# Gate units placed between input-stage steps, a two-level recurrence, and expert rows through DRAM

**Trace summary.** The page is one execution under the profiler, slowest core; times in us unless marked ns, Lnnn a source line. Parts: engine busy times, 40 slices in busy tenths (PEclk is TensorE's granted clock), DMA queues, the critical chain, the costliest instruction groups (busy, mean ns, idle before and its releaser), DMA issues.

```text
span 2525.6 us, 30375 instructions
## 1 busy us (share of the span) xinstructions
PE 2178.9 (86%) x11239; PEld 1751.9 (69%) x11239; DVE 1614.9 (64%) x1900; ACT 1161.9 (46%) x1134; POOL 283.1 (11%) x604
## 2 busy tenths in 40 slices
PE   4989966686999999589747569999999999999997
PEld 1657746575777877558546458888888888888885
DVE  3473365245355445564443468888888888888887
ACT  2223241324222222323413327777777777777775
POOL 2005830011000000004840100000000000000000
PEclk9979997897999999789867769999999999999998
DMA  8555201353322222267014439999999999999993
GB/s 265 194 206 204 92 1 45 111 179 82 103 67 85 99 85 99 71 213 240 28 30 140 167 111 364 336 365 335 362 336 363 335 371 328 371 327 371 328 372 121
DMA packets 247896, 524.32 MB, mean 208 GB/s; under 512 B 13352, under 2 KB 66432, under 8 KB 247808
## 3 DMA queue, kind: packets, MB, share of 16 engines
q1 hardware_dynamic: 231968, 487.69, 54.3%
q0 software_dynamic: 6736, 20.72, 2.8%
q10 hardware_dynamic: 9104, 14.72, 1.7%
HBM read 505.75 MB, written 13.14 MB: 205 GB/s over the span
## 4 chain that ended last, share of the span: by engine, by line
PE 69%; DVE 11%; ACT 5%; POOL 5%; issue 4%; DMA 4%; SPq 2%; DVEq 0%; ACTq 0%; POOLq 0%
PE bank L451 59%; DMA raw<-in_w_mod 2%; ACT split L1032 2%; PE bank L483 2%; SPq L2203 2%; PE bank L880 1%; DVE split L1412 1%; POOL recur_tmp L2111 1%; POOL ssm_state L2113 1%; POOL recur_tmp L2108 1%; POOL recur_tmp L2109 1%; PE bank L713 1%; PE bank L909 1%; DVE block_in_f L1890 1%; DVE norm_tmp L1579 1%
## 5 line engine op out<-in xcount | busy, mean ns | idle before, releaser
L1412 DVE TENSOR_TENSOR split<-raw,split 128x2048 fp32r<-128x2048 f32 x221 | 506.0, 2296 | 357.2 <-ACT split L1032 357.0
L451 PE MATMUL bank<-split,block_in 128*128 128x512 f32 x2688 | 639.0, 394 | 8.2 <-DVE block_in L1417 8.2
L451 PEld LDWEIGHTS bank<-split,block_in 128*128 128x128 f32 x2688 | 502.0, 188 | 118.0 <-issue 14.7
L1032 ACT ACTIVATE split<-raw 128x2048 fp32r<-128x2048 f32 x221 | 423.1, 1915 | 246.7 <-PE bank L451 239.0
L451 PE MATMUL bank<-HT,split 128*128 128x512 f32 (+1 forms) x1824 | 382.7, 372 | 7.4 <-DVE HT L1417 3.7
L451 PEld LDWEIGHTS bank<-HT,split 128*128 128x128 f32 x1824 | 322.1, 192 | 65.7 <-DVE HT L1417 4.1
L451 PE MATMUL bank<-split,block_hidden 128*128 128x512 f32 x1344 | 314.7, 390 | 0.0
L451 PEld LDWEIGHTS bank<-split,block_hidden 128*128 128x128 f32 x1344 | 251.7, 188 | 51.9
L451 PE MATMUL bank<-split,HT 128*128 128x512 f32 (+1 forms) x816 | 177.7, 380 | 30.1 <-DVE HT L1417 25.2
L451 PEld LDWEIGHTS bank<-split,HT 128*128 128x128 f32 x816 | 146.5, 200 | 63.3 <-DVE HT L1417 26.2
L451 PE MATMUL bank<-split,hidden 128*128 128x512 f32 x528 | 130.8, 406 | 16.2 <-DVE YA L1867 15.4
(11 more groups left out here) (330 smaller groups left out, 2363.2 us busy)
## 6 DMA issues: line engine op xcount, KB each, us to landing
raw<-in_w_exp_up SPq DMA_DIRECT2D x56, 1024.0 KB, 5.6
raw<-in_w_mod SPq DMA_DIRECT2D x48, 1024.0 KB, 6.6
raw<-in_w_exp_down SPq DMA_DIRECT2D x48, 1024.0 KB, 5.9
raw<-in_w_exp_gate SPq DMA_DIRECT2D x40, 1024.0 KB, 5.8
raw<-in_w_in SPq DMA_DIRECT2D x26, 1024.0 KB, 5.1
exp_small<-in_w_exp_gate SPq DMA_DIRECT2D x24, 1024.0 KB, 6.4
exp_tok<-in_w_exp_gate SPq DMA_DIRECT2D x24, 1024.0 KB, 5.8
exp_x<-in_w_exp_up SPq DMA_DIRECT2D x24, 1024.0 KB, 7.2
```

Source lines behind the costliest of these rows:

```text
L451: ins = nc.tensor.matmul(outp, lhs(x, w), rhs(x, w), start=start and j == 0, stop=stop and j == 2)
L1032: nc.scalar.activation(split[:, slot, 0, :], src, ACT.Copy).then_inc(w_round, 1)
L1412: V_.tensor_tensor(split[:, slot, 1, :], src, split[:, slot, 0, :].bitcast(F), ALU.subtract).then_inc(w_split, 1)
```

**Timings so far.**

| what | value |
|---|---|
| median of 3 executions | 2527.07 us (2525.0 to 2529.9) |
| profiled execution, its own time | 2528.34 us |
| its span | 2525.6 us |
| PE, DVE, ACT, POOL busy | 2178.9, 1614.9, 1161.9, 283.1 us |
| chain that ended last, by engine | PE 69%, DVE 11%, ACT 5%, POOL 5%, issue 4%, DMA 4% |
| layer 1, 1102 to 1164 us (input stage) | DMA share 0.76 at 271 GB/s, granted clock 0.83 |
| layer 1, 1164 to 1210 us (gate units) | PE busy 46.00 of 46.00 us |
| layer 1, 1210 to 1265 us (attention) | PE busy 37.35 us, POOL busy 47.56 us |
| period of the expert loop, from the chain of waits | 126.0 us, 8 turns, first product at 1493.3 us |
| last product of the loop ends; end of the span | 2493.2 us; 2525.6 us |
| highest GB/s in a fortieth of the span (63.1 us), in the loop | 372 |

**Computes.**

```python
p = h @ w_in            # columns: q, k, v, u (SSM input), g_attn (1024), g_ssm (1024)

def _diag_scan(u, a_bar, b_bar, s0, reverse):
    bu = jnp.einsum('blgh,gph->blgp', u.astype(jnp.complex64), b_bar)
    a = jnp.broadcast_to(a_bar, (1, L) + a_bar.shape)
    a_cum, s = lax.associative_scan(_scan_combine, (a, bu), reverse=reverse, axis=1)
    ...

m = jax.nn.sigmoid(g_attn) * (o_attn @ w_pa) + jax.nn.sigmoid(g_ssm) * (y_ssm @ w_pb)

top_v, top_i = lax.top_k(logits, TOP_K)          # 2 of 8 experts for each latent token
top_w = jax.nn.softmax(top_v, axis=-1)
gates = jnp.sum(one_hot(top_i, N_EXPERTS) * top_w[..., None], axis=-2)
for e in range(N_EXPERTS):
    y = y + gates[:, e:e + 1] * _swiglu(hf, wg[e], wu[e], wd[e])
```

**Modification.** Three things are changed. In each layer the first four gate units are no longer after the SSM input stage but in it, half a unit in each of its eight steps, on other PSUM banks. The recurrence on GpSimd runs on two levels: seven steps inside all eight groups of eight chunks at once (128x512), seven steps of 128x64 over the groups' ends, and seven steps of 128x448 that add the carried state; it first computes powers 1 to 8 of the chunk factor. In the expert layer each token's row is stored to its two rows in DRAM by indirect DMA, each block reads its rows from there and transposes them, each block's output is stored to DRAM, and after the loop the two output rows of each token are fetched by indirect DMA and summed with their gates. Only the first block's rows are still gathered by matmuls. The DRAM rows are filled once beforehand (7.3 MB, DRAM to DRAM).

```diff
-            if i == 2:
-                mods(16 * (l + 1), 16 * (l + 2))
+            if i in (2, 3, 4):
+                m0 = 16 * (l + 1)
+                mods(m0 + (0, 4, 10)[i - 2], m0 + (4, 10, 16)[i - 2])
             rows(("gate", l, i), w, 0, 8, 1280 + 256 * i, 256)
...
+        AP8 = sb("chunk_powers", [P, 8, 3, G], F, r_ot + 8192)
+        RW8 = sb("scan_tmp", [P, 2, 2, G, 8], F, r_ot + 8192 + 3072)
...
+        XB = sb("block_rows", [P, D], F, r_qk + 8192)
+        YG = [sb(f"token_out{t}", [P, 2, D], F, (r_ot + 8192, r_uy)[t]) for t in range(2)]
...
+        hrows = nc.dram_tensor("block_in_rows", [MAXB + 2, P, D], F).ap()
+        yrows = nc.dram_tensor("block_out_rows", [MAXB + 1, P, D], F).ap()
...
+            def gate_half(l, i, f):
+
+                c0 = 0 if l == 0 else CTX
+                w = unit(("gate", l, i))
+                key = ("gate", l, i, f)
+                banks.begin(pe, key, 6 + f)
+                for k in range(KT):
+                    ins = mm3(bank(6 + f)[:, 0:N - c0], lambda x, q: w[q][:, k, f * P:(f + 1) * P],
+                              lambda x, q: HT[:, x, k, c0:N], k == 0, k == KT - 1)
+                if f == 0:
+                    banks.end(ins, key)
+                else:
+                    banks.end_unit(ins, key, U[("gate", l, i)])
...
-                for i in range(8):
-                    if i == 1:
+                for i in range(4, 8):
...
+                        gate_half(l, q // 2, q % 2)
...
-            def gather(name, i=None):
-
-                pe.wait_ge(pick_ready, 1 if i is None else i + 2)
+            def pick_rows():
+
+                pe.wait_ge(pick_ready, 1)
                 for half in range(2):
                     b = 3 - half
-                    banks.begin(pe, (name, half), b, i, MOE_USES[b])
+                    banks.begin(pe, ("ga0", half), b, None, MOE_USES[b])
                     for k in range(4):
                         for t in range(2):
                             kk = 4 * half + k
                             ins = nc.tensor.matmul(bank(b)[:, k * P:(k + 1) * P], YA[:, 2 + t, kk * P:(kk + 1) * P],
                                                    PICK[:, t, :], start=t == 0, stop=t == 1)
-                    banks.end(ins, (name, half), 0 if i is None else MOE_FULLS[b])
-
-            def scatter(name, i, done):
-
-                for nb in range(2):
-                    banks.released(pe, ("ye0", nb), done)
-                for t in range(2):
-                    for nb in range(2):
-                        b = (5, 7, 2, 3)[2 * t + nb]
-                        banks.begin(pe, (name, t, nb), b, i, MOE_USES[b])
-                        ins = nc.tensor.matmul(bank(b)[:, :], PUT[:, t, :], YE[:, nb * 512:(nb + 1) * 512],
-                                               start=True, stop=True)
-                        banks.end(ins, (name, t, nb), MOE_FULLS[b])
+                    banks.end(ins, ("ga0", half), 0)
+
+            def turn_rows(i):
+
+                pe.wait_ge(xb_landed, 16 * (i + 1))
+                for half in range(2):
+                    b = 3 - half
+                    banks.begin(pe, ("ga", half), b, i, MOE_USES[b])
+                    for k in range(4):
+                        kk = 4 * half + k
+                        ins = nc.tensor.transpose(bank(b)[:, k * P:(k + 1) * P], XB[:, kk * P:(kk + 1) * P], EYE)
+                    banks.end(ins, ("ga", half), MOE_FULLS[b])
...
-                    if c == 0:
-                        scatter("back", i, i)
-                    if c == 2:
-
-                        pe.wait_ge(gated_ready, i + 1)
-                        banks.begin(pe, "put", 2, i, MOE_USES[2])
-                        for t in range(2):
-                            ins = nc.tensor.transpose(bank(2)[:, t * P:(t + 1) * P], PICKG[:, t, :], EYE)
-                        banks.end(ins, "put", MOE_FULLS[2])
                     if c > 0:
                         turn_hidden(c - 1)
                     product("u", c)
                     if c > 0:
                         down(c - 1)
                 turn_hidden(NEC - 1)
-                gather("ga", i)
+                turn_rows(i)
...
+                pick_rows()
                 for nb in (1, 0):
                     banks.begin(pe, ("ye0", nb), nb, None, MOE_USES[nb])
-                    ins = nc.tensor.matmul(bank(nb)[:, :], PUT[:, 0, :], YA[:, 2, nb * 512:(nb + 1) * 512],
+                    ins = nc.tensor.matmul(bank(nb)[:, :], PICK[:, 0, :], YA[:, 2, nb * 512:(nb + 1) * 512],
                                            start=True, stop=True)
                 banks.end(ins, ("ye0", 0), MOE_FULLS[0])
-                gather("ga0")
...
+                    if q in (2, 4, 7):
+                        round_to(U[("gate", l, q // 2 + 1)])
+                    if q >= 1:
+                        gate_out((q - 1) // 2, (q - 1) % 2)
...
+                    if t == toks(l)[0]:
+                        act.wait_ge(scan_done, l + 1)
...
+                    for nb in range(2):
+                        banks.released(act, ("ye0", nb), done)
+                    act.dma_start(yrows[bass.ds(done, 1)].rearrange("b p d -> (b p) d"), YE[:, :]).then_inc(x_stored, 16)
...
-                            banks.wait(act, "put", i)
-                            banks.release(nc.scalar.activation(PUT[:, :, :].rearrange("p a b -> p (a b)"),
-                                                               banks_t[2][:, 0:2 * P], ACT.Copy), "put")
+                            act.wait_ge(h_scattered, 64)
+                            act.dma_start(XB[:, :], hrows[bass.ds(i + 2, 1)].rearrange("b p d -> (b p) d")).then_inc(xb_landed, 16)
...
+                    act.wait_ge(h_filled, 16 * 9)
...
+                    act.wait_ge(x_stored, 16 * (blocks + 2))
+                    act.nop().then_inc(y_all, 1)
...
-                    if c == 0:
-                        add_block("back", i)
-                    if c == 1:
-                        picks(PICKG, i, gated_ready, gates=True)
-                        picks(PICK, i + 1, pick_ready)
...
+                first_block()
                 plan()
...
+                dve.wait_ge(ld_tab, 16)
                 banks.wait(dve, "rank")
                 rank = banks_t[1][:, 0:3 * NE].rearrange("p (t e) -> p t e", t=3)
-                s8 = SLOT[:, :, 0:NE]
-
-                chain(V_.tensor_scalar(s8, rank[:, 0:2, :], 1.0, None, ALU.add))
-                chain(V_.tensor_tensor(s8, s8, SEL[:, :, :], ALU.mult))
-                chain(V_.tensor_scalar(s8, s8, -1.0, None, ALU.add))
-                banks.release(V_.tensor_scalar(OV[:, 0, :], rank[:, 2, :], float(P) + 0.5, None, ALU.is_gt), "rank")
+                banks.release(V_.tensor_copy(RANK[:, :, :], rank), "rank")
                 banks.released(dve, "rank")
+                chain(V_.scalar_tensor_tensor(SLOT0[:, :], RANK[:, 0:2, 0], 1.0, SEL[:, :, 0], ALU.add, ALU.mult))
+                chain(V_.tensor_scalar(SLOT0[:, :], SLOT0[:, :], -1.0, None, ALU.add))
+                for t in range(2):
+                    ins = V_.tensor_scalar(PICK[:, t, :], TAB[:, 1, :], SLOT0[:, t:t + 1], None, ALU.is_equal)
+                ins.then_inc(pick_ready, 1)
...
+            def destinations():
...
+                V_.tensor_copy(DESTI[:, :, :], DEST[:, :, :]).then_inc(dest_ready, 1)
...
-                    dve.wait_ge(ld_tab, 16)
-                    picks(PICK, 0, pick_ready)
                     block_in("ga0")
...
+                    destinations()
...
-                    add_block("back_last", blocks - 1)
                     for t in range(2):
-                        for nb in range(2):
-                            banks.released(dve, ("back_last", t, nb), blocks - 1)
+                        dve.wait_ge(yg_landed[t], 32)
+                        chain(V_.tensor_scalar(YA[:, t, :], YG[t][:, 0, :], RW[:, t, 6:7], None, ALU.mult))
+                        V_.scalar_tensor_tensor(YA[:, t, :], YG[t][:, 1, :], RW[:, t, 7:8], YA[:, t, :], ALU.mult, ALU.add)\
+                            .then_inc(summed, 1)
+                    dve.wait_ge(summed, 2)
...
+                for k in (1, 2, 4):
+                    m0, m1 = (flat[:, x * 512:x * 512 + k * 2 * G].rearrange("p (k r g) -> p k r g", k=k, r=2) for x in range(2))
+                    re = AP8[:, k - 1:k, 0:1, :].broadcast_to([P, k, 2, G])
+                    im = AP8[:, k - 1:k, 1:3, :].broadcast_to([P, k, 2, G])
+                    nc.gpsimd.tensor_tensor(m0, re, AP8[:, 0:k, 0:3:2, :], ALU.mult).then_inc(pool_step, 1)
+                    nc.gpsimd.tensor_tensor(m1, im, AP8[:, 0:k, 2::-2, :], ALU.mult).then_inc(pool_step, 1)
+                    pool.wait_ge(pool_step, n + 2)
+                    nc.gpsimd.tensor_tensor(AP8[:, k:2 * k, 0:3:2, :], m0, m1, ALU.add).then_inc(pool_step, 1)
...
-                for c in range(1, C - 1):
-                    state, nxt = S[:, :, :, c], S[:, :, :, c + 1]
```

(115 more changed lines are left out.)

49 lines of the change are left out of this document (32 added, 17 removed).

**Predicted.** TensorE was taken to bound the input stage and loop, with exceptions, DMA becoming the loop's limit after the change. Gains of 18 + 30 + 26 + 6 − 10 = 70 us gave 2457 us, range 2428 to 2490.

**Effect.** The edit cost 2.0% of the run time.

The kernel with the change took 2580.2 us (median of 4, 2577.15 to 2581.1) where the kernel before took 2528.47 us: a ratio of 1.0204, interval 1.019 to 1.0219, so it is slower by about 52 us. The profiled execution took 2580.15 us, its span is 2578.3 us, 52.7 us more than before.

The account below looks back on a forecast made before the run.

Parts of the forecast that it names:

- Moving half of them, 44.5 us, into the stage fills those 21 us.: SSM input stage: moved gate units fill TensorE's waits for modulation weights, taking 18 us off layer 0.
- 12 us more from the same move: Layer 1: the moved gates give another 12 us, part of the 30 us forecast for that layer.
- The four DMA waits of 5.2 us in the chain: Layer 0 input stage: about 5.2 us each in 61 us, taken as TensorE waiting for modulation weights.
- The time for DMA, put at 73 us: Input stage: 20 MB instead of 16, at 275 GB/s, stays under the 85 us of TensorE work.
- It then ends before attention, so that wait goes.: Layer 1: the shorter recurrence removes the read-out's wait of 16.7 us.
- The recurrence, forecast at 75 us: GpSimd's two-level form: 7 narrow steps and 14 wide ones at 1 us an operation, against 131 us before.
- The loop, forecast at 26 us less: Expert loop: DMA becomes the limit and a turn falls from 126 to about 122.7 us, over eight turns.
- The forecast of TensorE's work in a turn: Expert loop: without scatter and gather matmuls but with transposes, TensorE alone needs 119.8 us a turn.
- In front of the loop: Ahead of the expert loop: the first gather no longer waits for the whole plan; about 6 us gained after the fill.
- the 5 us set aside for the fill of 7.3 MB: Ahead of the loop: the fill competes with the ring's loads, leaving about 6 of about 11 us.
- Behind it: After the loop: last store, two rounds of indirect fetches and four VectorE operations, about 17 us, replace 7: plus 10.
- The prediction's own way to a slower kernel: Extra DMA and fill starve the weight ring, turns take 132 us, wide GpSimd operations 2 us: near 2545 us; slower 0.04.

**Why the prediction was wrong.**

The forecast was 2457 us (2428 to 2490), a gain of 70 us; the kernel became 52 us slower.

**The main cause.** Four gate units were moved into the SSM input stage, and there they filled nothing: the stage of layer 0 went from 61 to about 115 us, that of layer 1 from 62 to 94 us. The recurrence on GpSimd can begin only when the stage ends, so it began 56 us later (272 against 216 us) in layer 0, and in layer 1, counted from the start of the stage, 31 us later (94 against 63 us) while attention came only 13 us later, so that less work was left to cover it (30 us between its start and that of attention, 48 before). With the old one-level recurrence and the moved gates the kernel took 2550.0 us, with neither 2510.64: 39 us for the move alone, and TensorE waited 33.6 us for the recurrence of layer 1 where it waits 17.6 without the move. The two-level scan, without gain or clear loss with the gates behind the stage (2514.07 against 2510.64, +3 us), adds another 28 to 30 us with the gates in it (2580.2 against 2550.0), since its scratch lies in the attention-output buffer and attention comes to wait for the late scan (15.2 and 23.4 us on ScalarE), and since its wide operations hold up the softmax. With the scratch put where attention does not write yet, and the powers in narrower operations, the kernel took 2552.96 us, so that 27 us came back, 4.5 of them ahead of the input stage; attention of layer 1, which had gone from 47.1 to 77.9 us, then took 56.6, with the hold-ups still in it. The expert part was a gain: alone it made the kernel 0.7% faster, and in the chain of waits of the change it gives 16.0 us.

**The step that failed: "Moving half of them, 44.5 us, into the stage fills those 21 us."** "Them" are the gate units; the stage was to become 85 us long and layer 0 18 us faster, and with 12 us more from the same move layer 1 30 us faster. The stage became 115 us long, and from its start to the store of the read-out layer 0 lost 34.8 us and layer 1 28.6. The four DMA waits of 5.2 us in the chain were read as idle time of TensorE. They are not: a piece of the chain runs from the release of a buffer to the landing of its next load, and TensorE may work all the while. The stretch's own row had the figure, 52.96 us busy of 61, so at most 8 us could be filled, and with 44.5 us more TensorE needed 97.5 us and not 85 (98.12 measured). The time for DMA, put at 73 us, comes to 76 for 20 units of 1.05 MB at 275 GB/s, which alone would change nothing. What TensorE waited for the modulation weights in that stretch (who waited for whom: us in total, times, longest), before:

```profile
PE bank L483 <- DMA raw<-in_w_mod: 3.2, 4, 2.5
```

and after, from 157 to 272 us:

```profile
PE bank L492 <- DMA raw<-in_w_mod: 9.9, 2, 9.3
```

It rose. A gate unit takes one of the three raw buffers until ScalarE and VectorE have split it, and the modulation units queue behind. The chain of after shows one such case:

```profile
190.76 1.91 ACT split L1035
...
192.69 2.30 DVE split L1430
...
195.01 0.37 SPq L2233
...
195.42 7.54 DMA raw<-in_w_mod
```

SyncE, which issues the loads in order, waited 24.1 us for this one split, and from 178 to 195 us the DMA engines stood nearly still (the row ends with the granted clock, the DMA share and GB/s):

```profile
SPq L2233 <- DVE split L1430: 24.1, 1, 24.1
```

```profile
178.00:195.00 17.00, 12.11 (x80) 9.31 (x80) 8.51 (x14) 7.87 (x11) 0.00 (x0) 1.00 0.09 32
```

The unit had been requested at 162 us, and ScalarE split it only when its program came to it at 190.76. The split's end frees the buffer, three loads are issued at once, the first is there at 200.4 us, and until then TensorE has had nothing for 9.3 us. So the moved units took DMA time away from the very loads whose waits they were to fill. Whether an earlier split would save the placement was not run. So the stage with the gates behind it took about 15 us more than before (first row maximum of attention at 323.6 against 305.1 us, of which 3.9 lay ahead of the stage), where 18 us less were forecast. The prediction's sum gives the recurrence, which hangs on the stage's end, no later start in either layer.

**"It then ends before attention, so that wait goes."** TensorE's wait of 16.7 us ahead of the read-out of layer 1 did go, but because attention became longer, from 47.1 to 77.9 us between its first row maximum and its last eviction, in part by its own wait for the same recurrence. The diff shows the scan's wait in front of the first eviction, and the prediction gave it no price.

**The recurrence, forecast at 75 us**, took 100, and 115 before (124 in layer 1) where 131 were reckoned. (Seven narrow steps of 2.1 us and 14 wide ones of four operations at 1 us add up to 71; the prediction does not say where the other 4 come from.) An undisturbed operation of 128x512 is 1.3 to 1.7 us and not 1 (1.2 to 1.4 for 128x448), as two-input operations were sized by a copy's row; those that meet VectorE take over 3. That the two engines stretch each other was in no term of the sum. The Trainium skill, "SBUF — State Buffer", section "Who interferes with whom", says that VectorE and GpSimd share a port pair as an exclusive lock which the other engine waits out; by that rule, the traces agree, with 1103 ns (median) beside wide GpSimd operations against 160 ns beside the narrow ones of the old recurrence for a VectorE operation on two elements, and 1223 ns before and after the change for the reduction that reads PSUM. Through this, longer operations on one of the two cost the other more for each meeting.

**The loop, forecast at 26 us less, gave 12.5**: 1.2 us in each of the seven full turns (126.0 to 124.8) and 4.1 in the first. The forecast of TensorE's work in a turn was right, 119.8 us (119.84 measured, 125.41 before), but its reason for what sets the turn was wrong: DMA was called the limit (122.7 us a turn), and with half of each weight load left out the turn stayed at 124.75 us. Work turned into idle time, from 0.6 to about 5 us a turn. TensorE's waits over seven turns (us in total, times, longest), before and after:

```profile
PE bank L451 <- DVE block_in L1417: 4.2, 7, 0.6
```

```profile
PE bank L460 <- DVE block_in L1435: 11.9, 6, 2.0
PE bank L894 <- DVE block_hidden L1435: 9.4, 7, 1.3
PE bank L460 <- DVE split L1430: 8.9, 11, 1.2
```

It waits longer for the block's input, then 1.3 us between the transposes, and for splits at the start of the turn, where 3.4 us of scatter used to stand in a gap that the order of work on ScalarE and VectorE sets: the split that ends it came 9.6 us after a turn's first matmul where it came 8.6 before.

**In front of the loop** 12.2 us came where 6 were forecast. In the chain before, 10.7 us of planning on VectorE and then 6.1 us of gather stood one after the other; in the chain after, 4.4 us of a shorter plan are left, and the gather (5.6 us from 1540.2 us) runs beside it. That accounts for the whole gain, so the 5 us set aside for the fill of 7.3 MB do not show; no run takes the fill alone away. **Behind it** 8.7 us were added, 10 were forecast: that term held. The prediction's own way to a slower kernel was loads so starved that a turn takes 132 us; the turns took 124.8, and the loss came from the input stage, which it held for a sure gain.

**What to carry to other kernels.**

Before work is moved into a "hole", read the hole from the engine's busy time and its own waits in that stretch; DMA pieces of the chain of waits overlap with work and are no measure of idle time. Ask which buffer the moved work's data will hold, and until when: here one unsplit unit kept the loads behind it back for 24 us. Then ask who waits for the end of the stage that becomes longer: here a serial recurrence started 56 us later in one layer and 31 us later in the other, and even in its old form TensorE waited 16 us longer for it. And scratch laid into a buffer that "is free by then" is a bet on the schedule; with the schedule moved in the same change it turned into waits of 15 and 23 us.

**What the runs showed of the hardware.**

- GpSimd's 128x64 operation takes 0.35 us and the 128x512 one 1.3 to 1.7 us undisturbed: eight times the elements for about four to five times the time. The old form needed 62 steps and the new one 21, and the whole fell only from 115 to 100 us in layer 0 and from 124 to 101 in layer 1.
- Both engines pay when they meet: a GpSimd operation of 1.3 us took 3.2 us beside a 2.3 us split of VectorE, and a VectorE operation of 0.16 us took 1.1 us beside a GpSimd one of 1.2.
- Weight loads in the loop reached 361 GB/s at a DMA share of 0.97 without bounding it: with half of each load left out, at 186 GB/s and 0.63, the turn was the same.
